# A decoder layer: normalised tiles cast to bfloat16 before their transposes, and the second half's buffers laid out anew

**Profiler page.** The page is one execution under the profiler, slowest core; times in us unless marked ns, Lnnn a source line. Parts: engine busy times, 40 slices in busy tenths (PEclk is TensorE's granted clock), DMA queues, the critical chain, the costliest instruction groups (busy, mean ns, idle before and its releaser), DMA issues.

```text
span 2194.3 us, 35677 instructions; the slowest of 8 cores (2146.3 to 2194.3 us)
## 1 busy us (share of the span) xinstructions
PE 1878.6 (86%) x11353; PEld 948.2 (43%) x11504; DVE 1263.0 (58%) x1683; ACT 788.4 (36%) x1443; POOL 235.3 (11%) x386
## 2 busy tenths in 40 slices
PE   3699999758888659989989989989899998998974
PEld 1344444545666334443443444434444444444332
DVE  1634445335455257388478558648738838838736
ACT  1122232647787334243233324314314314314401
POOL 2212122301000010010010010010000001001011
PEclk9899999878897869999999999999999999999987
DMA  9536544885400544536536535454553653552520
GB/s 153 96 63 98 90 80 72 121 134 87 99 2 2 162 140 118 159 101 199 161 106 178 164 114 172 139 161 121 159 181 96 195 180 89 186 178 86 159 67 39
DMA packets 178722, 269.26 MB, mean 123 GB/s; under 512 B 64944, under 2 KB 81584, under 8 KB 176944
## 3 DMA queue, kind: packets, MB, share of 16 engines
q1 hardware_dynamic: 162624, 228.49, 34.9%
q0 software_dynamic: 15920, 38.48, 12.9%
HBM read 284.01 MB, written 43.38 MB: 149 GB/s over the span
## 4 chain that ended last, share of the span: by engine, by line
PE 60%; DVE 15%; issue 11%; ACT 5%; another core or an unknown queue 3%; DMA 3%; SPq 2%; POOL 1%; DVEq 1%; ACTq 0%; POOLq 0%
PE ps L490 13%; PE ps L479 12%; PE ps L299 7%; PE ps L455 5%; PE ps L295 5%; DVE x L843 4%; PE ps L415 4%; PE ps L437 3%; PE ps L374 3%; DVE lnst L832 3%; DVE cacc L916 2%; ACT PT L628 2%; PE ps L406 2%; DMA wog<-tape 2%
## 5 line engine op out<-in xcount | busy, mean ns | idle before, releaser
L479 PE MATMUL ps<-CC,ring 128*128 128x512 bf16 x2751 | 643.8, 387 | 51.8 <-DVE gT L948 45.8
L479 PEld LDWEIGHTS ps<-CC,ring 128*128 128x128 bf16 x2816 | 277.4, 99 | 387.7 <-issue 83.4
L490 PE MATMUL ps<-ring,gT 128*128 128x512 bf16 x1381 | 303.9, 379 | 2.6 <-DVE gT L948 1.2
L691 ACT ACTIVATE cacc<-cacc 128x512 f32<-128x512 f32 x176 | 110.9, 630 | 429.1 <-DVE cacc L919 429.1
L681 ACT COPY abuf<-ps 128x512 f32<-128x512 f32 x176 | 102.8, 584 | 409.3 <-PE ps L479 409.3
L490 PEld LDWEIGHTS ps<-ring,gT 128*128 128x128 bf16 x1408 | 137.6, 98 | 167.6 <-issue 1.9
L803 DVE TENSOR_TENSOR PT<-PT,mLU 128x1024 bf16<-128x1024 bf16 (+1 forms) x172 | 118.6, 689 | 149.3 <-ACT PT L628 149.2
L916 DVE SCALAR_TENSOR_TENSOR cacc<-abuf,cw,cacc 128x512 f32<-128x512 f32 x176 | 131.7, 748 | 124.8 <-ACT cacc L684 124.8
L628 ACT ACTIVATE PT<-ps 128x1024 bf16<-128x1024 f32 (+1 forms) x172 | 167.9, 1012 | 87.0 <-PE ps L374 87.0
L1026 POOL TENSOR_SCALAR mvr<-mvr 128x1 f32<-128x1 f32 x96 | 43.1, 449 | 1308.4 <-DVE mvr L836 1308.4
L860 DVE SCALAR_TENSOR_TENSOR x<-x,ps 128x1024 f32<-128x1024 f32 x32 | 37.8, 1216 | 238.3 <-PE ps L490 238.3
(11 more groups left out here) (91 smaller groups left out, 1915.3 us busy)
## 6 DMA issues: line engine op xcount, KB each, us to landing
ring<-tape SPq DMA_DIRECT2D x528, 256.0 KB, 2.8
wog<-tape SPq DMA_DIRECT2D x112, 256.0 KB, 5.4
tape<-wch POOLq DMA_DIRECT2D x84, 256.0 KB, 14.2
x<-x SPq DMA_DIRECT2D x32, 512.0 KB, 5.6
out<-x SPq DMA_DIRECT2D x32, 512.0 KB, 4.1
XT<-xT POOLq DMA_DIRECT2D x8, 1024.0 KB, 21.1
VB<-vscr SPq DMA_DIRECT2D x16, 512.0 KB, 6.4
vscr<-vst SPq DMA_DIRECT2D x32, 128.0 KB, 5.1
```

The costliest lines, as they stand in the source:

```text
L479: ins = pe.matmul(ps[:, 2 * half + f % 2, :], lhsT=ring[m % NR][:, 128 * kc:128 * (kc + 1)], rhs=CC[:, kc, 512 * w:512 * (w + 1)], start=( ...
L490: ins = pe.matmul(ps[:, 2 * tt + hf, :], lhsT=gT[:, f, 128 * tt:128 * (tt + 1)], rhs=ring[m % NR][:, 512 * hf:512 * (hf + 1)], start=(f == ...
```

**Timings so far.**

| what | value |
|---|---|
| time, median of 3 runs | 2203.35 us (lowest 2202.55) |
| profiled execution | 2195.95 us |
| its span, slowest core (of 2146.3 to 2194.3) | 2194.3 us |
| mean granted TensorE clock of that core | 0.932 |
| TensorE busy | 1878.6 us (86%) |
| VectorE busy | 1263.0 us (58%) |
| ScalarE busy | 788.4 us (36%) |
| TensorE in 705 to 750 us, in 1080 to 1260 us | 30.70 of 45 us, 165.18 of 180 us |
| f32 transposes (L444) | 512 |
| PSUM copies of them into CC (L653) | 64 of 994 ns |

**Reference program.**

```python
h = x @ w_in                              # [q | k | v] 8 heads of 64, [u | z] 8 groups of 64
attn = dilated_attention(rope(q), rope(k), v)        # windows/dilations (128,1) (512,4) (2048,16)
gm   = chunked_gmlp(gelu(u), gelu(z), ...)           # 128x128 causal mixing of LN(z)
x = LN1(alpha * x + concat(attn, gm) @ w_o)
a = causal_dwconv3(x @ w_ff_a)                       # 1024 -> 2816
x = LN2(alpha * x + (gelu(a) * (x @ w_ff_b)) @ w_ff_down)
x = LN3(alpha * x + sigmoid(x @ w_ple_gate + b_ple_gate) * (p @ w_ple_in))
```

**Modification.**

- ScalarE writes a bfloat16 copy `xb` of each normalised tile (`cast_x`); TensorE transposes `xb` instead of the float32 tile, into one PSUM bank instead of two, and waits for the cast instead of the normalisation. The cast stands behind ScalarE's halo copy (and tanh) and ahead of its Gelu, at the same f as the transposes.
- The ring has nine buffers instead of ten.
- The second half's buffers have new addresses. Those loaded first lie where the last head pair keeps nothing, so that the output weights, x, six LN vectors and the `wple` weights are loaded once the third head pair is done; cw, cb and the zeroing of `halo` stand at the kernel's start. The ring and the seventh vector still wait for the end of attention.
- The first window's output projections begin behind the last mask, with two tiles in banks 0 to 3, ahead of the last attention outputs of the others.

```diff
-NR = 10
+NR = 9
-    identf = sb("identf", [128, 128], F32, c0)
+    identb = sb("identb", [128, 128], BF16, c0)
...
-    x1s = [sb("x1_%d" % i, [128, 4, D], F32, 110 * KB + 16 * KB * i) for i in range(2)]
-    gT = sb("gT", [128, NF, 512], BF16, 142 * KB)
...
+    x1s = [sb("x1_0", [128, 4, D], F32, 114 * KB), sb("x1_1", [128, 4, D], F32, 151 * KB)]
+    wog = [sb("wog%d" % i, [128, D], BF16, 130 * KB + 2 * KB * i) for i in range(8)]
+    wple = [sb("wple%d" % i, [128, D], BF16, 146 * KB + 2 * KB * i) for i in range(2)]
+    gT = sb("gT", [128, NF, 512], BF16, 167 * KB)
...
+    xb = sb("xb", [128, D], BF16, 209 * KB)
...
+    CASTS = [(0, 0, tt) for tt in range(4)]
+    for w in range(NW):
+        CASTS += [(1, w - 1, tt) for tt in range(4) if w] + [(0, w + 1, tt) for tt in range(4) if w < NW - 1]
+    CASTS += [(1, NW - 1, tt) for tt in range(4)]
+    CPLACE = {key: i for i, key in enumerate(CASTS)}
...
         def transposes(w, tt, ln, bank):
-            ln_wait(pe, ln, w, tt)
+            pe.wait_ge(s_xb, CPLACE[(ln, w, tt)] + 1)
             for k in range(8):
-                ins = pe.transpose(out=ps[:, bank + k // 4, (k % 4) * 128:(k % 4 + 1) * 128],
-                                   in_=x1s[w % 2][:, tt, 128 * k:128 * (k + 1)], identity=identf[:])
+                ins = pe.transpose(out=psb[:, bank, 128 * k:128 * (k + 1)], in_=xb[:, 128 * k:128 * (k + 1)], identity=identb[:])
...
         pe.wait_ge(s_idf, 16)
-        pe.wait_ge(s_cg, 32)
+
+        pe.wait_ge(s_mk, 4 * NG)
+        wo(0, 0, 0)
+        wo(0, 1, 2)
         pe.wait_ge(s_norm, 64)
-        wo(0, 0, 4)
-        wo(0, 1, 6)
-        wo(0, 2, 0)
-        wo(0, 3, 2)
-        transposes(0, 0, 0, 4)
-        transposes(0, 1, 0, 6)
-        transposes(0, 2, 0, 0)
-        transposes(0, 3, 0, 2)
+        wo(0, 2, 4)
+        wo(0, 3, 6)
+        for tt in range(4):
+            transposes(0, tt, 0, 2 * tt)
...
-                     in_=ps[:, bank:bank + 2, :].rearrange("p a (k c) -> p (a k) c", c=128)).then_inc(ct, 1)
+                     in_=psb[:, bank, :].rearrange("p (k c) -> p k c", c=128)).then_inc(ct, 1)
+
+        def cast_x(ln, w, tt):
+
+            ln_wait(act, ln, w, tt)
+            act.copy(out=xb[:], in_=x1s[w % 2][:, tt, :]).then_inc(s_xb, 1)
...
                 if w and f - 1 in GATE:
                     tanh(w - 1, GATE.index(f - 1))
+                if w and f in TR2:
+                    cast_x(1, w - 1, TR2.index(f))
+                if w < NW - 1 and f in TR1:
+                    cast_x(0, w + 1, TR1.index(f))
                 act.wait_ge(s_c2, n + 1)
                 act.activation(out=cacc[aj][:], in_=cacc[aj][:], func=AF.Gelu).then_inc(s_gl, 1)
         for tt in range(4):
+            cast_x(1, NW - 1, tt)
             copy_T(NW - 1, tt, s_tr2, s_ct2, 6)
             tanh(NW - 1, tt)
...
+        dve.memset(halo[:], 0.0).then_inc(s_halo0, 1)
         dve.wait_ge(s_invf, 16)
...
-        dve.wait_ge(s_cg, 32)
-        dve.memset(halo[:], 0.0).then_inc(s_halo0, 1)
         dve.wait_ge(s_cw, 16)
-        dve.wait_ge(s_lnp, 16 * 7)
+        dve.wait_ge(s_lnp, 16 * 6)
...
-        sp.wait_ge(s_norm, 64)
+
+        sp.wait_ge(s_acc, 48)
         for i in range(4):
             sp.wait_ge(s_tape[i], 16 * (NCHUNK // 4))
         load_wo()
         for tt in range(4):
             load_x(0, tt)
-        for nm in LNP:
+        for nm in LNP[:6]:
             sp.dma_start(out=lnp[nm][:], in_=ln_d[nm][0, :].partition_broadcast(128)).then_inc(s_lnp, 16)
-        sp.dma_start(out=cw[:], in_=cw_d).then_inc(s_cw, 16)
-        sp.dma_start(out=cb[:], in_=cb_d).then_inc(s_cb, 16)
+        for k in range(2):
+            sp.dma_start(out=wple[k][:], in_=tape[82 + k]).then_inc(s_wple[k], 16)
+        sp.wait_ge(s_norm, 64)
         for m in range(NR):
             ring_load(m)
-        for k in range(2):
-            sp.dma_start(out=wple[k][:], in_=tape[82 + k]).then_inc(s_wple[k], 16)
+        sp.dma_start(out=lnp[LNP[6]][:], in_=ln_d[LNP[6]][0, :].partition_broadcast(128)).then_inc(s_bpl, 16)
```

More of the change, by code:

```diff
@@ L162, in build @@
     lnp = {nm: sb("lnp_" + nm, [128, D], F32, t0 + 4 * KB * i) for i, nm in enumerate(LNP)}
-    x1s = [sb("x1_%d" % i, [128, 4, D], F32, 110 * KB + 16 * KB * i) for i in range(2)]
-    gT = sb("gT", [128, NF, 512], BF16, 142 * KB)
[L165 to L174, removed]
+    gtmp = [sb("gtmp0", [128, D], F32, 110 * KB), sb("gtmp1", [128, D], F32, 219 * KB + 128)]
+    x1s = [sb("x1_0", [128, 4, D], F32, 114 * KB), sb("x1_1", [128, 4, D], F32, 151 * KB)]
+    wog = [sb("wog%d" % i, [128, D], BF16, 130 * KB + 2 * KB * i) for i in range(8)]
+    wple = [sb("wple%d" % i, [128, D], BF16, 146 * KB + 2 * KB * i) for i in range(2)]
+    gT = sb("gT", [128, NF, 512], BF16, 167 * KB)
+    pT = sb("pT_sb", [128, 2, 512], BF16, 189 * KB)
+    ring = [sb("ring%d" % i, [128, D], BF16, 191 * KB + 2 * KB * i) for i in range(NR)]
+    xb = sb("xb", [128, D], BF16, 209 * KB)
+    abuf = [sb("abuf%d" % i, [128, 520], F32, 211 * KB + 2080 * i) for i in range(2)]
+    cacc = [sb("cacc%d" % i, [128, 512], F32, 215 * KB + 128 + 2 * KB * i) for i in range(2)]
+    cw = sb("cw", [128, 3 * NF], F32, 223 * KB + 256)
+    cb = sb("cb", [128, NF], F32, 223 * KB + 256 + 288)
+    halo = sb("halo", [128, NF, 2], F32, 223 * KB + 256 + 384)
     G = attention_tiles()
@@ L203, in build @@
     s_acc, s_rc, s_norm, s_d16 = (sem(n) for n in ("acc_done", "recip_done", "attn_done", "d16_used"))
-    s_lnp = sem("lnp_in")
+    s_lnp, s_bpl = sem("lnp_in"), sem("bpl_in")
     s_cw, s_cb, s_halo0 = (sem(n) for n in ("cw_in", "cb_in", "halo_zero"))
@@ L215, in build @@
     s_aff = [sem("ln%d_done" % i) for i in (1, 2, 3)]
+    s_xb = sem("x_cast")
     s_tr1, s_tr2, s_ct1, s_ct2 = (sem(n) for n in ("x1_transposed", "x2_transposed", "x1T_copied", "x2T_copied"))
@@ L665, in act_program @@
         for tt in range(4):
-            copy_T(0, tt, s_tr1, s_ct1, (4, 6, 0, 2)[tt])
+            cast_x(0, 0, tt)
+            copy_T(0, tt, s_tr1, s_ct1, 2 * tt)
         saved = ac.n
@@ L887, in add3 @@
                                      op0=ALU.mult, op1=ALU.add).then_inc(s_x3, 1)
-        dve.wait_ge(s_cg, 32)
-        dve.memset(halo[:], 0.0).then_inc(s_halo0, 1)
         dve.wait_ge(s_cw, 16)
-        dve.wait_ge(s_lnp, 16 * 7)
+        dve.wait_ge(s_lnp, 16 * 6)
         for tt in range(4):
-            add1(0, tt, (4, 6, 0, 2)[tt])
+            add1(0, tt, 2 * tt)
             meanvar(0, 0, tt, s_x1a)
@@ L899, in dve_program @@
         for w in range(NW):
+            if w == 1:
+                dve.wait_ge(s_bpl, 16)
             for f in range(NF):
@@ L967, in pool_program @@
         pool.dma_start(out=perm[:], in_=perm_d).then_inc(s_perm, 16)
+        pool.dma_start(out=identb[:], in_=ident_d).then_inc(s_idf, 16)
         for j in range(2):
@@ L1066, in sp_program @@
                              in_=bs_d[2 * gp + hf, :].partition_broadcast(64)).then_inc(s_lz, 16)
-        sp.dma_start(out=identf[:], in_=ident_d).then_inc(s_idf, 16)
+        sp.dma_start(out=cw[:], in_=cw_d).then_inc(s_cw, 16)
+        sp.dma_start(out=cb[:], in_=cb_d).then_inc(s_cb, 16)
         for i, src in enumerate((rt[5], rt[6], rt[7])):
```

**Predicted.** VectorE's idle hand-over was taken to lie on the path setting the end, and TensorE, over nine tenths busy, to bound the loop. 2203 - 32 + 24 + 3 = 2198 us, put at 2193 for overlapping waits; range 2172 to 2212 us.

**Outcome.** The kernel now needs 0.72% less time.

The changed kernel takes 2184.95 us (median of 15 runs) against 2202.39 us of the kernel before (15 runs). The ratio is 0.9928, interval 0.9911 to 0.9946: 0.7% faster, clear of noise, but little for a change that rearranges half of the kernel.

A forecast was written before the change was run, and what follows sets the result against it.

The forecast's parts named there:

- the two opposing pieces: Between attention and second half, 32 us saved; in the window loop behind it, about 24 us added over seven windows.
- Hand-over: From attention to the first up projection: start moves from 797.90 to near 765 us, 32 us off the path.
- The step that named the cause: After the last head pair, VectorE idles 37.28 us for the small cw load, issued behind nineteen others.
- Bfloat16 transposes: On TensorE in the loop, eight transposes take about 0.45 us instead of 0.87, giving back 0.42 us a tile.
- The cast: On ScalarE in the loop, about 1.0 us (by the tanh, 1.06 us), for which TensorE must now wait.
- Loop: Eight windows of 512 tokens: about +3.5 us a window, over seven windows +24 us.
- The prediction's own terms for one window: Up stage: f=4 +2.3, f=5 and f=7 +0.6 each; next window's last two tiles +0.5 each, two before gain 0.4 each.
- The final step: In the loop, some waits overlap existing waits for VectorE, so the likeliest time is 2193 us instead of 2198.
- The rival: In the loop, 1.05 us of ScalarE work ahead of the Gelu is the cost: time near 2185 us; no chance given.
- The strongest way to a slower kernel: Every second-normalisation cast holds TensorE as at f=4 and delays the Gelu, about 11 us a window, ending at 2250 us.
- Tail: Behind the loop, at the kernel's end: about 3 us added.

**Why the prediction was right, and where a step of it was not.**

The main cause of the outcome: the early loads, together with output projections that begin before attention ends, take 28 to 31 us off the hand-over, and TensorE's new wait for ScalarE's cast puts 21 to 25 us back into the loop. Both are shown by doing one part alone: with the new layout, the early loads and the early projections but float32 transposes and no cast the kernel took 2174.55 us (ratio 0.9872, 0.9800 to 0.9944), its hand-over 28.0 us and its loop 1322.5 us; with the cast and bfloat16 transposes alone, in the old layout, it took 2217.97 us (ratio 1.0070, 1.0036 to 1.0104), its loop 1342.9 us against 1319.1 us before. Together they took 2184.95 us (ratio 0.9928, 0.9911 to 0.9946). The prediction said 2193 us, 2172 to 2212 us, within 2%. The time lies in that range, and the two opposing pieces are the predicted ones; but a gain of 10 us was forecast and 17 were measured, and the stages of the two profiled executions, -28, +25 and +0.6 us, add to only -2.6. That the total came as close as it did is in part luck.

**Hand-over, predicted -32 us, measured -28 us.** On the core that was slowest in the profile before, the first addition on VectorE was expected near 737 us and came at 736.72; the first up projection was expected near 765 us and came at 763.81, after 797.90 before. The prediction was read from that core, whose idle time of 37.28 us was the longest of the eight (24.1 to 37.3, mean 28.9 us) and whose hand-over was 8 us above the mean, so the mean over cores fell by less (56.1 to 28.2 us). The step that named the cause failed: it said that VectorE stood idle for the small cw load. With cw and cb loaded at the kernel's start and nothing else changed, VectorE still stood idle for 31.80 us on that core (mean of the eight 32.2 us), now for the last of the vectors, and the hand-over stayed at 59.4 us. The name beside a wait was the last of a batch of 7.9 MB that moves at 262 GB/s, 30 us; moving the batch ahead, into the last head pair, where the queues were 1% busy before, took the wait away. The size was about right because the whole batch had been moved. A part of it belongs to the output projections, which no run moved alone: TensorE started them at 732.95 us, and without their new place they could not have started before the last attention output ended at 736.25 us, so up to 3.3 us of the gain may be theirs (an estimate from this timeline).

**Bfloat16 transposes, predicted 0.45 us for eight instead of 0.87, measured 0.44.** The count from a quarter of a 512-column matmul holds. PSUM — Partial Sum Buffer in the Trainium skill (Specifications) says that a transpose writes the input's type uncast to PSUM. The trace agrees: the copy of them out of PSUM reads bf16. It is no quicker for that: its median is 994 ns, as it was from f32.

**The cast, predicted about 1.0 us, measured 1.05 us.** ScalarE: Activation LUTs in the Trainium skill (What ACT_TABLE_LOAD costs) gives 186 ns + 0.833 ns an element without pointer operands, an estimate of 1.04 us for 1,024; the trace agrees (median 1045 ns).

**Loop, predicted +24 us, measured +25 us (1319.1 to 1343.8, mean over cores).** The prediction's own terms for one window, 2.3 + 0.6 + 0.6 + 0.5 + 0.5 - 0.4 - 0.4, add to 3.7 us and not 3.5, so to 26 us for seven windows. From the start of the second up projection of f=4 to what follows the transposes went 2.60 us before and 4.96 us after: +2.36, predicted +2.3. At f=5 and f=7 it was +0.61 and +0.63, predicted +0.6 each. The shortest up stage over all cores went from 131.3 to 134.8 us, +3.5, as predicted. Inside this sum three terms were off and cancelled. At f=8 the gate before had waited 0.82 us for VectorE, which TensorE's delay now covers (0.64 us back). At f=17 the 0.43 us that f=16 saved went into a longer wait for VectorE (1.00 to 1.43 us). At f=19 and f=20 the cost was 0.67 and 0.19 us instead of 0.5 each. The first window, which has the transposes of f=16 to f=20 only, grew by 1.4 us (100.7 to 102.1). The final step, which took 5 us off the sum because waits would overlap, has no support in the loop: waits did overlap, and the loop still grew by the full sum.

The clock fell too, but does not account for the growth: the loop's mean granted clock went from 0.980 to 0.971, as TensorE spent 10 us of an up stage at 1.2 GHz instead of 7 (mean over cores). But half of the added time lies ahead of the second up projection of f=4, which both kernels reach 25.08 us into the stage, and the steps above were read in stretches at a granted clock of 1.00.

The rival, that ScalarE's extra work itself slows the chain through the Gelu, is refuted: with the casts made at the same places while no transpose waited for them the kernel took 2174.59 us and its loop 1322.4 us, the same as without casts (2174.55 and 1322.5 us). The strongest way to a slower kernel, all four casts of the second normalisation holding TensorE as at f=4, did not occur: at f=2 the transposes did start 0.9 us late, but the next thing TensorE waits for there is VectorE, and the second up projection of f=4 began 12.66 us after that of f=2, as before (12.65).

Where the cast stands in ScalarE's order explains only a part. With the cast ahead of that step's copies the waits for it on one core fell from 41 to 21, and the up stage was no longer up to f=19 than without casts. At f=19 and f=20, where the cast follows a normalisation that has only just ended, the waits stayed (1.75 and 2.62 us), and the loop fell by 7 us of 21; the time, 2183.01 us, cannot be told from 2184.95.

**Tail, predicted +3 us, measured +0.6 us.** This term was too large, and 0.6 us is within what kernels without a cast in the tail show (69.7 to 71.0 us). TensorE's wait for the cast (3.63 us at each of the last two tiles on core 0) took the place of one for VectorE (3.33 us) before.

**What stays open.** The loop costs 21 to 25 us in the profiles, but the timed runs put the cast at 15 us (interval 8 to 23, in the old layout) and 12 us (0.9928 against 0.9872, whose interval is wide). The choice of the slowest core does not explain it: the means over the cores of the timed runs differ by 13 us (2182.2 to 2195.2, old layout) and 15 us (2152.5 to 2167.8, new layout). Some 10 us may be in the spread of the first half, where cores of one run differ by 30 us and the kernels' means lie between 725 and 738 us without an order that any of the changes would explain. Most of the spread arises in the first head pair of attention, which took 79 to 100 us on the eight cores before (the last one 73 to 75 us), and the shorter first halves tend to have the higher granted clock (710.5 us at 0.922 and 737.1 us at 0.903 in the execution before); why, no run shows.

**What to carry to other kernels.**

Before an operand is made cheaper for the bounding engine, look when the conversion can end, in the order of the engine that makes it: 0.43 us saved for a tile are lost several times over if the converted tile comes 1 to 2.6 us after the moment at which the original could be read. The work of the conversion may be free and the wait for it is not. And the transfer named beside a wait is only the last of its batch: add up what was issued with it, divide by the rate of that stretch, and see whether that fills the wait before moving the named one.

**What the runs showed that was not expected.**

- A dependent wait of TensorE cost more here than the idle time that the profile shows beside it. At f=5 the idle is 0.88 us, but transposes started 1.91 us after the start of the four matmuls ahead of them, against 0.87 us before: 1.04 us later. The 1.03 us shown for those matmuls reach past the 0.86 us after which the next could have started, and that overlap is lost too.
- The hand-over was 51 to 64 us on the eight cores before and 28.2 to 28.3 us on all of them after. The wait for the batch not only took long, it also spread the cores.
- The early loads hardly disturbed the attention beside which they run: the last head pair took 74.6 to 75.0 us (mean over cores) in the four kernels that have them and 73.7 to 74.4 in the three that do not. On core 0 they brought the DMA share of the stretch from 626 us to the end of attention from 0.01 to 0.25, and the stretch kept its clock (0.86 and 0.87).
